# A two-layer decoder trunk on one core: the row maximum folded into the bias add, V products of two heads in turn, and the experts' token rows moved through DRAM slots by indirect DMA

### Which function is being tuned?

```python
# layer 0: x = x + conv_module(x); x = x + swiglu(rmsnorm(x), ...)
# layer 1:
q, k, v = projections of rmsnorm(x)          # 16 heads of 64, 3 dilated groups, 256 tokens
sc = einsum('bqhd,bkhd->bhqk', q, k) * 64**-0.5 + band_bias   # NEG outside the band
# softmax over the keys of all three groups together (log-sum-exp weights), then times v
x = x + o @ w_o
# experts: top 2 of 8, FE = 3584
h = rmsnorm(x, norm_g)                       # (256, 1024)
top_val, top_idx = top_k(h @ w_router, 2)
gates = softmax(top_val)
combine = sum(one_hot(top_idx, 8) * gates[..., None], axis=1)
for e in range(8):
    y = y + combine[:, e:e+1] * (silu(h @ w_gate[e]) * (h @ w_up[e])) @ w_down[e]
x = x + y
```

### What was edited?

In attention, `tensor_tensor_reduce` adds the bias and reduces in one instruction, with a scale of -1 and a minimum; Exp takes its input with a scale of -1. The V products of the two heads of a pair alternate, each head writing its own 64 partitions. In the expert stage GpSimd works out a slot (job and place) for each token and choice, writes the rows of `h_tok` to `x_slots` in DRAM by four indirect DMAs, and at the end reads each token's two result rows from `y_slots` by four more. From the second job on, `x_slot` is loaded and transposed; each job's result is copied by ScalarE and written to `y_slots`. VectorE weights and adds the two rows at the end. 8 MB of slots are first written from an input of zeros, on SyncE's queue amid the attention loads.

```diff
@@ sync @@
+            sp.dma_start(x_slots.rearrange("(j p) d -> j p d", p=P), a["c_unused"].rearrange("(j p) d -> j p d", p=P)).then_inc(slots_cleared, 16)
+            sp.dma_start(y_slots[NE * P:].rearrange("(j p) d -> j p d", p=P), a["c_unused"][NE * P:].rearrange("(j p) d -> j p d", p=P)).then_inc(slots_cleared, 16)
...
+                sp.wait_ge(x_sent, 16 * 2 * NB)
+                sp.wait_ge(gather_mm, job.j + 1)
+                sp.dma_start(x_slot[:, :], x_slots[bass.ds((job.j + 1) * P, P), :]).then_inc(x_slot_in, 16)
                 for d in range(FE_KC // 2):
                     load_expert_slab(*job.down(d), a["down"][bass.ds(expert, 1), d:d + 1])
@@ tensor @@
-            def pv(head):
-                h = head % 8
-                pe.wait_ge(at_ta, 2 * head + 2)
...
-                for g in range(NG):
-                    v = slice(g * 512 + h * DH, g * 512 + h * DH + DH)
-                    nc.tensor.matmul(o, v_tok[:, 0, v], pt[:, g, 0:SEQ], start=g == 0, stop=False)
-                    ins = nc.tensor.matmul(o[:, P:SEQ], v_tok[:, 1, v], pt[:, g, SEQ:SEQ + P], start=False, stop=g == NG - 1)
+            def pv(pair):
+                pe.wait_ge(at_ta, 4 * pair + 4)
...
+                for g in range(NG):
+                    for first in (True, False):
+                        for i in range(2):
+                            h = (2 * pair + i) % 8
+                            o = tb[DH * i:DH * i + DH, 2 + pair % 2, 0:SEQ]
+                            v = slice(g * 512 + h * DH, g * 512 + h * DH + DH)
+                            if first:
+                                nc.tensor.matmul(o, v_tok[:, 0, v], probs_t[:, i, g, 0:SEQ], start=g == 0, stop=False)
+                            else:
+                                ins = nc.tensor.matmul(o[:, P:SEQ], v_tok[:, 1, v], probs_t[:, i, g, SEQ:SEQ + P], start=False, stop=g == NG - 1)
...
+                    if n % 4 == 1 and n - n0 >= 5:
+                        pv((n - 5) // 4)
                     if n > n0:
                         probs_transposes(n - 1)
-                    if n % 2 and n - n0 >= 3:
-                        pv((n - 3) // 2)
...
+            def slot_transposes(job):
+                pe.wait_ge(x_slot_in, 16 * job)
+                for k in range(KC):
+                    ins = transpose(tb[:, k // 4, (k % 4) * P:(k % 4) * P + P], x_slot[:, k * P:k * P + P])
+                ins.then_inc(gather_mm, 1)
...
-            def scatter(j, last=False):
-                pe.wait_ge(y_done, j + 1)
-                pe.wait_ge(put_t_done, j + 1)
-                for b in range(NB):
-                    for c in range(2):
-                        ins = nc.tensor.matmul(tb[:, 2 * b + c, :], put_t[:, b, :], y_e[:, c * 512:c * 512 + 512], start=True, stop=True)
...
-                    if first:
-                        scatter(j)
-                    else:
-                        pe.wait_ge(sum_done, j + 2)
+                    if not first:
                         act_transposes(jc)
...
                         act_transposes((j + 1) * FE_CHUNKS)
-                        gather(j + 1)
-                        pe.wait_ge(put_done, j + 1)
-                        for b in range(NB):
-                            ins = transpose(tb[:, 3, b * P:b * P + P], put[:, b, :])
-                        ins.then_inc(put_tr, 1)
+                        slot_transposes(j + 1)
@@ scalar @@
+            def y_out(j, after):
+                for s in (1, 3):
+                    act.wait_ge(slab_used[s], after.use[s])
+                act.wait_ge(y_sent, 16 * j)
+                nc.scalar.copy(y_e[:, :], acc[:, 2:4, :].rearrange("p i n -> p (i n)")).then_inc(y_done, 1)
+                act.wait_ge(y_done, j + 1)
+                nc.scalar.dma_start(y_slots[bass.ds(j * P, P), :], y_e[:, :]).then_inc(y_sent, 16)
...
                 for q in range(2):
                     split_slot(*after.gate_up(q, 0))
+                y_out(j, after)
@@ gpsimd @@
+            for b in range(NB):
+                for i in range(2):
+                    at = bass.IndirectOffsetOnAxis(ap=slot_of[:, 2 * b + i:2 * b + i + 1], axis=0)
+                    G.indirect_dma_start(x_slots, at, h_tok[:, b, :], None).then_inc(x_sent, 16)
+            n_over = pool.value_load(job_list[0:1, JOB_COUNT:JOB_COUNT + 1], min_val=0, max_val=3)
+            pool.wait_ge(y_sent, n_over * 16 + NE * 16)
...
+            for b in range(NB):
+                for i in range(2):
+                    at = bass.IndirectOffsetOnAxis(ap=slot_of[:, 2 * b + i:2 * b + i + 1], axis=0)
+                    G.indirect_dma_start(y_of[b][:, i, :], None, y_slots, at).then_inc(y_own_in[b][i], 16)
@@ vector @@
-                V.tensor_tensor(sc, ps, bias_t[:, h % 2, :, SEQ - nk:SEQ], ALU.add).then_inc(at_add, 1)
-                dve.wait_ge(at_add, n + 1)
-                V.reduce_max(small[:, 20 + n % 2:21 + n % 2], scores[:, n % 2, 0:NG * nk], AX.X, negate=True).then_inc(at_max, 1)
+                V.tensor_tensor_reduce(sc, ps, bias_t[:, h % 2, :, SEQ - nk:SEQ], -1.0, 1e38, ALU.add, ALU.min,
+                                       small[:, 20 + n % 2:21 + n % 2]).then_inc(at_add, 1)
...
-            def take_y(job):
...
-            def add_sum(j):
...
+                    ins = V.scalar_tensor_tensor(x[:, b, :], y_of[b][:, i, :], gate2[:, b, 3 + i:4 + i], x[:, b, :], ALU.mult, ALU.add)
```

More of the change, by code:

```diff
@@ L73, in host_constants @@
     iota = np.tile(np.arange(P, dtype=np.float32), (P, 1))
-    return {"c_ident": ident, "c_before": before, "c_iota": iota}
+    unused = np.zeros((MAX_JOBS * P, D), np.float32)
+    return {"c_ident": ident, "c_before": before, "c_iota": iota, "c_unused": unused}
 def slab_of(w, k0, k, c0, n):
@@ L252, in build @@
             pick = sb("pick", [P, NB, P], where=ph)
-            put = sb("put", [P, NB, P], where=ph)
-            put_t = sb("put_t", [P, NB, P], where=ph)
+            x_slot = sb("x_slot", [P, D], where=ph)
+            y_own = sb("y_own", [P, 2, D], where=ph)
+            slot_f = sb("slot_f", [P, 8, NB, NE], where=ph)
+            slot_of = sb("slot_of", [P, 4], u32, where=ph)
             iota = sb("iota", [P, P], where=ph)
@@ L265, in build @@
             chosen = sb("chosen", [P, NB, NE], where=ph)
-            rank = sb("rank", [P, NB, MAX_JOBS], where=ph)
-            share = sb("share", [P, NB, MAX_JOBS], where=ph)
+            rank = sb("rank", [P, NB, NE], where=ph)
             over = sb("over", [P, 8, NE], where=ph)
             job_list = sb("job_list", [P, 16], i32, where=ph)
-            rk_now = sb("rk_now", [P, NB], where=ph)
-            sh_now = sb("sh_now", [P, NB], where=ph)
+        y_of = [y_own[:, :, :], h_t[:, :, :].rearrange("p (i k) t -> p i (k t)", i=2)]
+        x_slots = nc.dram_tensor("x_slots", (MAX_JOBS * P, D), f32).ap()
+        y_slots = nc.dram_tensor("y_slots", (MAX_JOBS * P, D), f32).ap()
         acc = ctx.enter_context(nc.psum_tensor("acc", [P, 4, 512], f32))
@@ L299, in build @@
         bias_t_in = [sem("bias_t_in0"), sem("bias_t_in1")]
-        at_qk, at_add, at_max, at_exp, at_norm, at_tr, at_ta, at_pv, at_o = (sem(n) for n in
-            ("at_qk", "at_add", "at_max", "at_exp", "at_norm", "at_tr", "at_ta", "at_pv", "at_o"))
+        at_qk, at_add, at_exp, at_norm, at_tr, at_ta, at_pv, at_o = (sem(n) for n in
+            ("at_qk", "at_add", "at_exp", "at_norm", "at_tr", "at_ta", "at_pv", "at_o"))
         rt_mm, rt_v, rt_e, rt_rank_in, rt_rank, rt_counts, rt_done = (sem(n) for n in
@@ L308, in build @@
         et_tr, et_hi, et_lo = sem("et_tr"), sem("et_hi"), sem("et_lo")
-        put_tr, put_t_done = sem("put_tr"), sem("put_t_done")
-        y_done, sc_mm, sum_done = sem("y_done"), sem("sc_mm"), sem("sum_done")
+        y_done, y_all, y_sent, sum_done = sem("y_done"), sem("y_all"), sem("y_sent"), sem("sum_done")
+        y_own_in = [[sem(f"y_own_in{b}{i}") for i in range(2)] for b in range(NB)]
         out_done = sem("out_done")
@@ L449, in _ @@
                 gate_up_slab(FIRST_JOB, 0, q, 0)
-            end = job_loops(sp, job_loads)
+            job_loops(sp, job_loads)
             for b in range(NB):
-                sp.wait_ge(sum_done, end.j + (2 + b))
+                sp.wait_ge(sum_done, b + 1)
                 sp.dma_start(out[0, b * P:(b + 1) * P], x[:, b, :]).then_inc(out_done, 16)
@@ L734, in _, with gather_first @@
             nc.tensor.matmul(acc[:, 3, 0:NE], ones[:, :], chosen[:, 1, :], start=False, stop=True).then_inc(rt_rank, 1)
-            def gather(job):
-                pe.wait_ge(pick_done, job + 1)
+            def gather_first():
+                pe.wait_ge(pick_done, 1)
                 pe.wait_ge(h_done, 1)
@@ L744, in gather @@
                 ins.then_inc(gather_mm, 1)
-            gather(0)
+            gather_first()
+            def slot_transposes(job):
[3 more added lines that the diff above has]
+                ins.then_inc(gather_mm, 1)
```

(110 more changed lines are left out.)

15 lines of the change are left out of this document (5 added, 10 removed).

### What did one profiled run look like?

One profiled execution on the slowest core, in us unless ns is written; L12 is line 12 of the kernel. 1 busy time (PEld: TensorE's weight loads), 2 busy tenths in 40 slices (PEclk: granted clock), 3 DMA queues, 4 the chain that ended last, 5 costly groups with the idle time before them and its releaser, 6 DMA issues.

```text
span 1740.2 us, 21675 instructions
## 1 busy us (share of the span) xinstructions
PE 1682.2 (97%) x7944; PEld 1390.1 (80%) x7944; DVE 1304.2 (75%) x1135; ACT 1057.4 (61%) x951; POOL 76.3 (4%) x135
## 2 busy tenths in 40 slices
PE   8979999999999989899999999999999999999998
PEld 5767999878767876688788788788788788788786
DVE  5894545556465656488888888888888898898897
ACT  5434444455454545377677677676776676777675
POOL 0260000000000000350000000000000000000000
PEclk9998999999889999799999999999999999999999
DMA  7112655544323524289999998999998999999896
GB/s 276 44 33 82 197 182 209 191 162 185 115 85 145 204 84 140 84 318 364 342 353 338 363 363 337 357 366 340 350 370 343 351 356 349 348 365 354 341 369 258
DMA packets 67319, 453.06 MB, mean 260 GB/s; under 512 B 8514, under 2 KB 9026, under 8 KB 16067
## 3 DMA queue, kind: packets, MB, share of 16 engines
q1 hardware_dynamic: 65506, 451.61, 69.5%
q10 hardware_dynamic: 1762, 0.77, 0.2%
HBM read 451.30 MB, written 1.05 MB: 260 GB/s over the span
## 4 chain that ended last, share of the span: by engine, by line
PE 92%; DVE 5%; ACT 1%; issue 1%; DMA 0%; ACTq 0%; DVEq 0%
PE acc L754 18%; PE acc L755 18%; PE acc L759 18%; PE acc L477 9%; PE acc L478 9%; PE acc L482 9%; PE tb L467 4%; DVE sb_conv_t L1311 3%; PE tb L742 2%; PE acc L670 2%; PE tb L776 2%; PE tb L694 1%; DVE sb_w_lo L1229 1%; PE tb L696 1%; PE acc L725 0%
## 5 line engine op out<-in xcount | busy, mean ns | idle before, releaser
L1229 DVE TENSOR_TENSOR sb_w_lo<-sb_raw,sb_w_hi 128x2048 fp32r<-128x2048 f32 (+2 forms) x434 | 957.0, 2231 | 171.7 <-ACT sb_w_hi L834 169.5
L834 ACT CAST sb_w_hi<-sb_raw 128x2048 fp32r<-128x2048 f32 (+2 forms) x434 | 802.4, 1870 | 281.6 <-DMA sb_raw<-in_gate_up 112.7
L754 PE MATMUL acc<-sb_w_hi,sb_xs_hi 128*128 128x512 f32 x896 | 358.0, 400 | 2.5 <-DVE sb_xs_lo L1532 2.5
L755 PE MATMUL acc<-sb_w_hi,sb_xs_lo 128*128 128x512 f32 x896 | 350.0, 391 | 0.0
L477 PE MATMUL acc<-sb_w_hi,sb_xt_hi 128*128 128x512 f32 (+1 forms) x672 | 249.7, 373 | 2.8 <-issue 1.8
L478 PE MATMUL acc<-sb_w_hi,sb_xt_lo 128*128 128x512 f32 (+1 forms) x672 | 246.9, 369 | 0.0
L759 PE MATMUL acc<-sb_w_lo,sb_xs_hi 128*128 128x512 f32 x896 | 240.0, 390 | 0.0
L754 PEld LDWEIGHTS acc<-sb_w_hi,sb_xs_hi 128*128 128x128 f32 x896 | 168.8, 188 | 38.4 <-issue 4.6
L755 PEld LDWEIGHTS acc<-sb_w_hi,sb_xs_lo 128*128 128x128 f32 x896 | 169.0, 189 | 35.4 <-issue 1.9
L759 PEld LDWEIGHTS acc<-sb_w_lo,sb_xs_hi 128*128 128x128 f32 x896 | 168.2, 188 | 35.5
L754 PE MATMUL acc<-sb_w_hi,sb_aet_hi 128*128 128x512 f32 x448 | 175.1, 391 | 0.0
(11 more groups left out here) (196 smaller groups left out, 1336.6 us busy)
## 6 DMA issues: line engine op xcount, KB each, us to landing
sb_raw<-in_gate_up SPq DMA_DIRECT2D x226, 1024.0 KB, 6.7
sb_raw<-in_down SPq DMA_DIRECT2D x112, 1024.0 KB, 6.6
sb_raw<-in_fixed SPq DMA_DIRECT2D x62, 1024.0 KB, 4.8
sb_raw<-in_fixed SPq DMA_DIRECT2D x32, 688.0 KB, 4.2
sb_bias_t<-in_bias SPq DMA_DIRECT2D x16, 384.0 KB, 3.1
sb_x<-in_x SPq DMA_DIRECT2D x1, 1024.0 KB, 5.3
sb_raw<-in_fixed SPq DMA_DIRECT2D x2, 512.0 KB, 4.0
out<-sb_x SPq DMA_DIRECT2D x2, 512.0 KB, 2.6
```

Of the source, the lines that this page charges most:

```text
L754: nc.tensor.matmul(o, xh[:, k0 + kk, :], wh[:, kk, col], start=first and kk == 0, stop=False)
L755: nc.tensor.matmul(o, xl[:, k0 + kk, :], wh[:, kk, col], start=False, stop=False)
L834: nc.scalar.copy(w_hi[:, s, 0:n], raw[:, s, 0:n]).then_inc(hi_done[s], 1)
L1229: V.tensor_tensor(w_lo[:, s, 0:n], raw[:, s, 0:n], w_hi[:, s, 0:n].bitcast(f32), ALU.subtract).then_inc(lo_done[s], 1)
```

### How long did it take before?

| | |
|---|---|
| time, median of 3 runs (lowest, highest) | 1742.12 us (1740.42, 1750.4) |
| the profiled execution: its time / its span | 1742.06 us / 1740.2 us |
| busy share of the span: PE, DVE, ACT, POOL | 97%, 75%, 61%, 4% |
| HBM read / written | 451.30 MB / 1.05 MB |
| chain that ended last: PE / DVE / ACT | 92% / 5% / 1% |
| attention units, about 468 to 527 us and 631 to 686 us: PE busy in 480 to 520 us, 640 to 680 us | 36.69, 35.86 us of 40; granted clock 0.91, 1.00 |
| expert stage, 760 to 1720 us in stretches of 100 us: PE busy, DMA share, rate | all of it; 0.90 to 0.96; 345 to 364 GB/s |

### Faster or slower?

Run time went down by 0.84%.

The changed kernel takes 1727.79 us (median of 7 runs, 1718.63 to 1733.96) against 1742.12 us before: a ratio of 0.9916, 95% interval 0.989 to 0.9941. It is faster by 0.8%, some 14 us, where 45 us were forecast, and lies above the range of 1678 to 1720 us. The profiled execution took 1718.63 us with a span of 1716.8 us.

The account below looks back on a forecast made before the run. TensorE was taken to bound the expert stage, with the weight stream close behind. Terms: 1742 - 41 (experts) - 12 (attention) + 7 (end) = 1696 us; predicted 1697 us, range 1678 to 1720 us.

Parts of the forecast that it names:

- 125 us a job fall to 120, 41 us in all: Expert stage: one-hot gather and scatter leave TensorE, eight transposes replace them; about 120 us a job, 41 us gained.
- TensorE's own 118.7 us: Expert stage: time per job without other limits, 6.4 us less a job, 51 us in all.
- the weight stream would take part of it back: Expert stage: 45 MB a job in 118.7 us needs 380 GB/s, more than any long stretch shows; hence about 120 us.
- the prediction's way to the other side: Expert stage: weight stream is the real limit at 350 GB/s, 129 us a job, 1769 us total; slower given 0.04.
- 12 us gained in attention: Attention: row maximum leaves VectorE and V products of two heads run side by side; 12 us gained together.
- The end of the kernel: After the last job: copy, DRAM write, four indirect reads and weighted sum replace copy, scatter and sum; about 7 us more.
- Clearing the slots: Writing the slots first: runs while the DMA queues are light, counted as nothing.
- TensorE busy nine tenths: Attention: TensorE's busy share, given as the reason for taking 12 us from row maximum and V products together.

### Why was the prediction wrong?

The direction was right and the size was not: 45 us forecast, 14 us measured (ratio 0.9916). All of the gain is the experts', and it was partly eaten by attention and by the end of the kernel.

- **Main cause of the gain: the gather and the scatter by one-hot products left TensorE.** The prediction had 125 us a job fall to 120, 41 us in all. With the expert part alone in place the kernel takes 1722.07 us against 1741.51 (ratio 0.9897). In its trace the eight jobs take 970.9 us against 1000.9 before, and in that of the whole change 965.3 us: 121.4 and 120.7 us a job, 30 and 36 us gained. The mechanism was right and the size somewhat large. The 120 us were a judgement between TensorE's own 118.7 us and what the stream would allow, not a sum, so that they came within 1.5 us is in part luck.
- **That the weight stream would take part of it back was right.** With only half of each weight loaded the jobs take 953.1 us, 119.1 us each, close to the 118.7 us that the prediction gave TensorE without other limits. The stream therefore costs 12 to 18 us of the 48 by which the jobs could have shortened. In the changed kernel the DMA engines are busy 0.98 of the time at 374 GB/s; the prediction's way to the other side, that the stream would keep to 350 GB/s and make the kernel slower, did not come. The Trainium skill, DMA: Bandwidth & Descriptors, section Specifications, gives about 358 GB/s as the limit of HBM for one core, half of the 716 GB/s of a stack with two cores; by that figure a job of 45 MB (44 of weights, 1 of rows) would take 126 us, an estimate, and nothing would be gained. The 374 GB/s measured over 950 us, with one core at work, decides against it here. Whether the added 1 MB a job or the weights' own pace sets the new limit was not tried.
- **The step that failed: 12 us gained in attention.** Nothing was gained, and by the traces 10 us were lost: the two halves of attention take 125.4 us where they took 115.0. By the medians the whole change is some 6 us slower than the same kernel with attention put back (1727.79 against 1722.07 us), with times that overlap. Each half of the step was wrong in its own way. Taking the row maximum off VectorE removed 22.5 us of its work in the two halves and moved nothing by itself (ratio 0.9989, interval 0.9976 to 1.0002): TensorE's waits for the scores end with the add, and they were as long as before, 2.6 us in the second half. The V products of two heads do run side by side, four passes in 0.60 us where two took 0.59, as the prediction supposed; but that edit alone made the kernel slower, 1754.42 us, ratio 1.007. The two edits together seem to lose less (6 us) than the second alone (13 us); why was not tried.
- **What the pairs cost is TensorE's clock first and its waits second.** With the V products in pairs alone, 88 us of the two attention halves ran at 1.2 GHz where 20 had. TensorE's busy time in them rose from 100.8 to 110.1 us although some 15.5 us of its work were gone (one head's V products for each of 8 pairs, 1.94 us at full clock), and its idle time rose from 14.2 to 23.1 us. So the clock took about 25 us (an estimate from these figures) and the waits 9, against the 15.5 gained. With the pairs placed the same way but the heads one after the other, TensorE had its old amount of work, and in the second half it was busy for 60.32 us where it had been for 45.65, at a clock of 0.71 where it had 1.00: less work is not the reason, the placement is. With idle transposes added to the paired kernel, its second half fell from 66.3 to 55.1 us and the clock rose from 0.67 to 0.94, though TensorE did more; the first half did not recover (66.8 to 69.1 us, clock 0.73).
- **What sets each fall of the clock off stays open.** Some 48 of the 88 us lie in a stretch at the start of each half, which begins some 19 us before the first V product, where TensorE had been given the same work as before; in the second half the clock fell there in the paired kernel and stayed at full in the kernel before. Nor does the length of one wait decide: the clock fell in the last part of a wait of 2.02 us in the paired kernel and stayed at full through one of 2.00 us with the idle transposes. That the loss itself is no chance is shown by all executions: a mean clock of 0.962 to 0.970 with the pairs alone, 0.975 to 0.981 in the kernel before.
- **The end of the kernel** was forecast as 7 us longer and is 9.5 us longer (18.8 against 9.3 us). The chain is the one supposed; its longest part is the indirect reads, 9.5 us from the first issue on GpSimd to the last landing. The prediction gave its parts no times, so which was too small is not known.
- **Clearing the slots** was counted as nothing. That holds: with attention put back the halves take 62.8 and 52.2 us with the clearing in them, as before.

In sum, of the 31 us between forecast and result about 18 are attention's (12 forecast as gained, 6 lost), about 12 the experts' (41 forecast; 19.4 measured for the expert part alone plus the 9.5 that its longer end costs make about 29) and 2.5 the end's. They come to 1.5 us too much: the forecast's own terms add up to 1696 us and not to its 1697, and the medians of the kernel before, 1742.12 and 1741.51 us, differ by 0.6. The prediction read "TensorE busy nine tenths" in attention as a reason that less work there gives less time. It gave no term to the waits between regrouped products, nor to the clock, which stood at 1.00 in the second half and had only room to fall.

### What carries over to other kernels?

Where a stretch of small products runs at full clock, look at the granted clock before and after regrouping them: here moving products together lengthened TensorE's waits and halved its clock for 68 us more, and both together cost more than running two side by side gave. Time two edits of one stage apart; here one moved nothing and the other lost, and an unrelated gain hid both. When TensorE is relieved in a streaming loop, compare the rate that the relieved loop will ask of DMA with what the busiest stretches show: here it would have asked for 380 GB/s (45 MB in 118.7 us), the stream gave 374, and the jobs took 2 to 3 us longer than that.

### What did the runs show of the hardware?

- Four passes of a 256-column product with 64 columns of weights, two into each half of the array, take 0.60 us, as long as two passes into one half (0.59 us).
- The DMA engines held 374 GB/s for 950 us at a busy share of 0.98, on one core, most of it weight loads of 1 MB, after 352 GB/s at 0.93 in the kernel before.
- The granted clock of TensorE was at half for 41 us of a 71.5 us stretch, and the same products that kept it busy for 45.65 us at full clock kept it busy for 60.32 us there. The busy share hardly shows it: 0.84 in the one and 0.87 in the other, because a product at half clock counts as busy for longer (two passes of a V product 1.06 us, 0.59 at full clock).
- Adding the bias and taking the row's minimum in one VectorE instruction takes 952 ns for 768 columns, as long as the add alone (951 ns), and 83 ns more to read the accumulator; the separate row maximum took 953 ns.
